# A weight stream with at most three units of 1 MB in flight in place of eight

### Which function is being tuned?

```python
def reference(x, norm_w, w_in, q_norm_w, k_norm_w, sinks, ret_gn_w, w_br_attn, w_br_ret, w_out):
    for layer in range(DEPTH):                       # DEPTH = 1
        h = _rmsnorm(x, norm_w[layer])
        u = jnp.einsum('bsd,dn->bsn', h, w_in[layer])
        aq, ak, av, az, rq, rk, rv, rz, ga, gr = _split_cols(u)
        o_a = _window_attention(aq, ak, av, q_norm_w[layer], k_norm_w[layer], sinks[layer])
        o_r = _retention(rq, rk, rv, ret_gn_w[layer])
        y_a = jnp.einsum('bsn,nd->bsd', (o_a * jax.nn.silu(az)).astype(x.dtype), w_br_attn[layer])
        y_r = jnp.einsum('bsn,nd->bsd', (o_r * jax.nn.silu(rz)).astype(x.dtype), w_br_ret[layer])
        merged = jax.nn.sigmoid(ga) * y_a + jax.nn.sigmoid(gr) * y_r
        x = x + jnp.einsum('bsd,de->bse', merged, w_out[layer]).astype(x.dtype)
    return x
```

### Which lines change?

Before SyncE issues unit u it now also waits until unit u-3 has landed. The ring keeps its eight slots, and the wait for the slot stays.

```diff
 RING = 8
+IN_FLIGHT = 3
 W_SLOTS = 2
...
                         sp.wait_ge(wide_done, n + 1)
                     else:
                         sp.wait_ge(deep_lo, 2 * (n + 1))
+                if u >= IN_FLIGHT:
+                    landed = u - IN_FLIGHT
+                    sp.wait_ge(raw_loaded[landed % RING], 16 * (landed // RING + 1))
                 src = stream[u] if u < len(UNITS) - OUT_UNITS else w_out[u - (len(UNITS) - OUT_UNITS)]
                 if u < LAST:
                     sp.dma_start(w_raw[:, u % RING, :], src).then_inc(raw_loaded[u % RING], 16)
```

### Where does the old version spend its time?

How to read it: one execution, slowest core, us unless ns; L and a number is a source line. 1 busy time by engine, 2 the same in 40 slices (tenths; PEclk the granted TensorE clock), 3 DMA queues, 4 the chain that set the end, 5 groups by cost and what they waited for, 6 DMA issues and landing times.

```text
span 508.9 us, 4469 instructions; the slowest of 8 cores (501.0 to 508.9 us)
## 1 busy us (share of the span) xinstructions
PE 392.6 (77%) x1944; PEld 180.8 (36%) x1944; DVE 96.3 (19%) x175; ACT 72.1 (14%) x116; POOL 1.4 (0%) x6
## 2 busy tenths in 40 slices
PE   3589769999949977675959998998876566656665
PEld 2353243544416352423415543333323333111243
DVE  1654412541022110101014211101010111210100
ACT  1542210452110210101013101110010000000000
POOL 0000000000000000000000000000000000000000
PEclk9999979999998989998999999999999999999998
DMA  8999999999999999999999999999999999999980
GB/s 195 348 342 345 347 348 325 334 344 339 349 342 346 332 333 344 346 344 342 343 331 333 345 339 346 340 346 329 337 341 343 336 347 344 320 341 346 344 287 27
DMA packets 24211, 166.80 MB, mean 328 GB/s; under 512 B 2880, under 2 KB 3264, under 8 KB 4224
## 3 DMA queue, kind: packets, MB, share of 16 engines
q1 hardware_dynamic: 24128, 166.52, 96.4%
q0 software_dynamic: 64, 0.00, 0.0%
HBM read 166.24 MB, written 0.26 MB: 327 GB/s over the span
## 4 chain that ended last, share of the span: by engine, by line
DMA 65%; PE 27%; DVE 4%; ACT 3%; issue 1%; SPq 0%; DVEq 0%
DMA w_raw<-stream 61%; PE wide_acc L819 10%; PE deep_acc L771 5%; DMA w_raw<-w_out 4%; PE deep_acc L772 4%; PE deep_acc L773 4%; DVE w_lo L484 3%; ACT w_hi L355 2%; PE wide_acc L838 1%; PE wide_acc L814 1%; PE mis L917 1%; PE deep_acc L931 1%; PE mis L741 0%; ACT squares L367 0%; PE deep_acc L932 0%
## 5 line engine op out<-in xcount | busy, mean ns | idle before, releaser
L819 PE MATMUL wide_acc<-w_raw,hT_own 128*64 128x512 f32 x704 | 163.2, 600 | 20.7 <-DMA w_raw<-stream 20.5
L819 PEld LDWEIGHTS wide_acc<-w_raw,hT_own 128*64 128x64 f32 x704 | 45.8, 136 | 117.4 <-issue 80.0
L771 PE MATMUL deep_acc<-w_hi,hT_hi 128*128 128x512 f32 x80 | 38.2, 478 | 31.3 <-DVE w_lo L484 31.2
L484 DVE TENSOR_TENSOR w_lo<-w_raw,w_hi 128x1024 fp32r<-128x1024 f32 x24 | 28.5, 1222 | 129.9 <-ACT w_hi L355 129.8
L814 PE MATMUL wide_acc<-w_raw,uT 128*64 128x256 f32 x256 | 31.2, 385 | 19.6 <-DMA w_raw<-stream 19.6
L819 PE MATMUL wide_acc<-w_raw,grT 128*64 128x512 f32 x128 | 31.0, 604 | 18.1 <-DMA w_raw<-stream 18.1
L819 PE MATMUL wide_acc<-w_raw,gaT 128*64 128x512 f32 x128 | 31.0, 605 | 6.7 <-DMA w_raw<-stream 6.5
L772 PE MATMUL deep_acc<-w_lo,hT_hi 128*128 128x512 f32 x80 | 35.9, 449 | 0.0
L773 PE MATMUL deep_acc<-w_hi,hT_lo 128*128 128x512 f32 x80 | 35.6, 445 | 0.0
L355 ACT ACTIVATE w_hi<-w_raw 128x1024 fp32r<-128x1024 f32 x24 | 24.2, 1049 | 74.1 <-DMA w_raw<-stream 69.8
L771 PEld LDWEIGHTS deep_acc<-w_hi,hT_hi 128*128 128x128 f32 x80 | 18.1, 227 | 43.4 <-DVE w_lo L484 20.1
(11 more groups left out here) (123 smaller groups left out, 196.1 us busy)
## 6 DMA issues: line engine op xcount, KB each, us to landing
w_raw<-stream SPq DMA_DIRECT2D x148, 1024.0 KB, 22.2
w_raw<-w_out SPq DMA_DIRECT2D x7, 1024.0 KB, 22.8
x_s<-x SPq DMA_DIRECT2D x2, 512.0 KB, 5.8
x_s<-x SPq DMA_DIRECT2D x1, 1024.0 KB, 18.7
w_raw<-w_out SPq DMA_DIRECT2D x4, 256.0 KB, 20.6
res<-x_own SPq DMA_DIRECT2D x1, 256.0 KB, 23.5
out<-out_s SPq DMA_DIRECT2D x2, 128.0 KB, 5.7
tab<-tables SPq DMA_DIRECT2D x1, 146.0 KB, 4.0
```

What stands on the lines that cost most here:

```text
L484: nc.vector.tensor_tensor(w_lo[:, s % W_SLOTS].rearrange("p k n -> p (k n)"), w_raw[:, u % RING, e * WIDE_KT * NB:(e + 1) * WIDE_KT * NB], ...
L771: nc.tensor.matmul(dst, hT_hi[:, kt, toks], hi, start=(kt == 0), stop=False)
L819: ins = nc.tensor.matmul(acc[a * CHUNK:(a + 1) * CHUNK, :], own_cols(pair, kt), w[:, k, a, :], start=first, stop=last)
```

### What were the times without the change?

| what | value |
|---|---|
| time | 507.62 us (505.66 to 508.66) |
| span of the profiled execution, slowest core | 508.9 us (cores: 501.0 to 508.9 us) |
| TensorE matmul busy | 392.6 us (77%) |
| VectorE, ScalarE busy | 96.3 us (19%), 72.1 us (14%) |
| DMA queue of SyncE | 166.52 MB, 96.4% of 16 engines' span |
| DMA rate, 50 to 480 us | 339 to 341 GB/s |
| chain that ended last | DMA 65%, PE 27% |
| one weight unit, issue to landing | 22.2 us (median of 148) |
| SyncE, one issue of a unit | 0.33 us |

### What was predicted before the run?

The prediction took the weight stream to bound the kernel. From 507.6 us it took off 3.1 us, half of the 6.3 us spread among the engines at the end, giving 504.5 us, range 499 to 515.

### Faster or slower?

About level: a run takes 0.39% less time than it did.

The kernel with at most three units in flight took 504.56 us (median, 502.96 to 505.98, 20 runs) against 506.56 us before (504.2 to 510.3, 20 runs). The ratio is 0.9961, 95% interval 0.9947 to 0.9974: 0.39% faster, 2.0 us. The range held the time, and the direction was the one of the likeliest case; the size was not: 3.1 us were forecast, and the gain is under the 0.5% to which 0.42 was given, so the outcome is the one within 0.5%, which had 0.26.

What follows compares the result with a forecast made beforehand.

Steps and rivals of the forecast that it cites:

- the likeliest case: Whole kernel: faster by over 0.5%, chance 0.42, against 0.26 for within 0.5% and 0.32 for slower.
- The stream bounds the kernel, and the limit moves no bytes: Weight stream: DMA engines busy until 488 us at about 340 GB/s, TensorE 77%; the change removes no bytes.
- Three units keep the sixteen engines full: Weight-stream queue: an issue's start-up, an estimated 4.3 us, fits under two queued units, 6.1 us.
- The engines don't end together, and the limit holds them together: Stream's end: last unit lands at 500.8 us, near 494.5 with even engines; 6.3 us are spread among them.
- The size of the term: End of the weight stream: half of the 6.3 us of unevenness is gained, 3.1 us.
- A leader's rate goes to the laggard: DMA engines: an idle leader gives its rate to laggards; a busy engine moved 24.6 GB/s instead of 21.8.
- The other side: leaders that pause for nothing, 514 us: Whole stream: leaders' pauses are lost, 3.11 instead of 3.07 us per unit, 6.4 us over 159; slower had 0.32.

### Why was the prediction right about the way and too large in size?

**The stream bounds the kernel, and the limit moves no bytes.** Right. The rate in the middle of the stream is 341 GB/s before and 340 after, and the chain that ended last is DMA for 91% after.

**Three units keep the sixteen engines full.** Right. The estimate was a start-up of 4.3 us under a queue of 6.1 us. Measured: with three in flight a unit lands 9.2 us after its issue, three times the 3.07 us that one takes; with two in flight it lands after 6.9 us, a unit comes every 3.45 us in place of 3.11, and the kernel takes 563.0 us, 11.3% more than before. Those 6.9 us less the 3.07 us of the unit itself put the start-up at 3.8 us, an estimate, near the 4.3 us.

**The engines don't end together, and the limit holds them together.** Right, and this is the main cause of the gain. The spread between the first and the last of the sixteen engines to land their part of one unit grows with eight in flight, from 3 us at unit 10 to 7 us at the end in an ordinary execution; with three it stays at 2.5 us from start to end. The last engine, which paces the kernel, takes 3.107 us per unit in place of 3.122, and unit 147 lands at 472.1 us in place of 474.2, while the mean engine takes 3.106 us in place of 3.102, a difference smaller than that between two traces of the kernel before (3.095 and 3.102). The drift can also be paid back late: with the limit set in only at unit 120 the spread fell from 6.0 us at unit 119 to 2.5 us at unit 120, and unit 147 landed at 472.1 us as well. The Trainium skill, "DMA: Bandwidth & Descriptors", section "Why a DMA increments its semaphore by 16 and not by 1", says that a DMA runs on up to 16 engines that finish independently. The landings agree: at the last full unit the sixteen are 2.6 us apart with three in flight, and 6.8 and 11.4 us in the two traces with eight.

**The size of the term.** This step failed. The prediction read 6.3 us of unevenness from the last 13 us of one execution and took half, 3.1 us; the gain is 2.0 us. That execution was an unusually long one. In it the last quarter of the last unit landed 8.2 us later on the last engine than on the median one (500.4 against 492.2 us, mean of cores). In a second trace of the same kernel that was 3.3 us (497.9 against 494.5 us), and in that trace half the unevenness would have been about 1.7 us. The cores' mean span was 504.6 us in the first trace, 501.9 us in 23 other executions. The time itself, 504.5 us forecast and 504.56 us measured, was met by luck: the 507.6 us that the 3.1 us were taken from, a median of three runs, stand 1.1 us above the 506.56 us of twenty, and this cancels the error of the gain.

**A leader's rate goes to the laggard.** Half right. The prediction took this from one stretch, in which a busy engine moved 24.6 GB/s in place of 21.8; that is the highest of the five stretches from 488 to 498 us, which give 19.4 to 24.6. The packets show it more plainly: in that trace a packet of 8 KB took a mean of 382 ns from 100 to 450 us, and 309 ns on every core from 492 to 494 us, when 32 to 75% of each core's engine time was idle. With the limit set in only at unit 120, the last engine's step fell from 3.10 to 2.86 us, 8%, while the others waited, but on the slowest core the rate fell to 246 GB/s in that stretch, and on core 0 to 170 while core 1 rose to 401 (the same four microseconds after each one's start): part of what a core gives up seems to go to another core. With 36 copies of 8 KB put on a single engine of each core the time rose by 10.8 us with eight in flight and by 6.9 us with three. So the limit turns a lag into a smaller stop of all engines; it doesn't make it free. The Trainium skill, "HBM Reference", section "Specifications (TRN2)", has two cores share the bandwidth of one memory domain, some 358 GB/s for each when both stream. The 340 GB/s of a core with all eight at work lie near that, and no run here had a core stream alone.

**The other side: leaders that pause for nothing, 514 us.** It didn't come with three in flight. The mean engine lost 0.004 us per unit, 0.6 us over the stream, where the rival wanted 0.04 us. The rival's 3.11 us per unit is what was measured with three in flight, but the last engine took 3.122 us before, not the 3.07 us that the rate gives. (The rival also counted 159 units; there are 156.) With two in flight all engines lose, 0.34 us per unit.

**What is not settled.** Some three fifths of the gain in time is the cores' mean span (500.7 us in place of 501.9), the rest is that the slowest of the eight stands out less (2.0 us above the mean in place of 2.7). With the limit only from unit 120 on, unit 147 landed as early as with the limit throughout, but the time was 505.5 us, a ratio of 0.9989 (0.9974 to 1.0003), and the slowest core stood out by 2.8 us. With the limit only up to unit 119 it was 504.7 us, 0.9972 (0.9955 to 0.999). In one trace of each the last quarter of the last unit landed at 497.9 us with eight in flight, 497.3 with the limit from unit 120 on, 496.8 with the limit up to unit 119 and 496.4 with the limit throughout. The median times stand in the same order, which fits that the very end of the stream sets them; with one trace of each, and 504.7 and 504.56 us within noise of each other, it is not shown. Why the late limit loses there is open. The late limit's gain in time is within its noise; it is the landings that show the payback. Why the engines drift with eight in flight was not tried.

### What carries over to other kernels?

A deep queue in one long stream is not free: each DMA engine runs through its own part, and the buffers that let it run ahead let the skew of sixteen engines pile up, to be paid by the one that lands last. Queue as many transfers as cover the time from issue to landing (here 6.9 us, so three of 3.07 us), and no more; here one too few cost 11%, five too many 0.4%. Read the DMA share in the last windows of a stream-bound kernel, and read it in two executions before its size is put into a sum.

### What did the runs show of the hardware that was not expected?

- The lag of the last DMA engine is not noise that evens out: it grew all along the stream, to 4.3 us behind the median engine at unit 150 in one execution and 9.6 us in another.
- In each core, 36 small copies on one engine, 0.2% of the core's bytes but 2.8% of what one of sixteen engines carries, cost the kernel 10.8 us, 2.1%.
- Of the 8 KB packets of the weights, more than half took 0.307 to 0.309 us, the shortest there was, and the mean was 0.384 us (second trace of before). At the end of the first trace, when 32 to 75% of each core's engine time was idle, the mean was 0.309 us: a packet gets through faster once others stop, and a laggard can catch up by it.
- With the limit set in at unit 120, core 0 fell to 170 GB/s from 382 to 386 us after its start, and core 1 moved 401 GB/s in the same stretch after its own, 18% over the usual 340.
